# A hybrid SSM, attention and Fourier backbone on eight cores: VectorE does the second of three evictions of each transposed attention map

## The edit

For the 64 long units the second round (512 of the 1280 columns, bank 7) is no longer evicted by ScalarE. VectorE copies it in its own program, behind the diagonal matrix of the same unit and ahead of the maxima of the next iteration. It waits there until the transposes of the second round are done. The short units have one round, and for them no eviction moves.

```diff
@@ ScalarE, at_ev
             for r, b, k0, n in rounds(kind):
+                if r == 1:
+                    continue
                 q.wait_ge("AT", i, r)
                 copy(K.AT[i % 2][:, k0:k0 + n, :]..., K.bank(b)[:, 0:128 * n], "ATv", i, r)
@@ VectorE, attn
+        def at_ev(i):
+            if i >= 2:
+                q.wait_ge("pv", i - 2)
+            for r, b, k0, n in rounds(unit(i)[2]):
+                if r == 1:
+                    q.wait_ge("AT", i, r)
+                    e.tensor_copy(out=K.AT[i % 2][:, k0:k0 + n, :]..., in_=K.bank(b)[:, 0:128 * n]).then_inc(*q.up("ATv", i, r))
@@ VectorE, the loop over the units
             if 1 <= i <= NU:
                 comb(i - 1)
+                at_ev(i - 1)
             if h >= 1 and o == 3:
                 ob(h - 1)
```

More of the change, by code:

```diff
@@ L1407, in comb @@
             e.tensor_scalar_mul(out=K.dg[c][:], in0=K.identb[:], scalar1=K.cmb[:, c:c + 1]).then_inc(*q.up("dg", i))
+        def at_ev(i):
[4 more added lines that the diff above has]
+                    q.wait_ge("AT", i, r)
+                    e.tensor_copy(out=K.AT[i % 2][:, k0:k0 + n, :].rearrange("q t n -> q (t n)"), in_=K.bank(b)[:, 0:128 * n]).then_inc(*q.up("ATv", i, r))
         def var(h):
```

## The computation

```python
def block(qi):
    s = jnp.einsum('bqhmd,bkhmd->bhmqk', qi.astype(F32), kf) * (DH ** -0.5)
    p = jax.nn.softmax(s, axis=-1)
    a = p[:, :, 0] - lam * p[:, :, 1]
    return jnp.einsum('bhqk,bkhe->bqhe', a, vf)
```

## Baseline

| what | value |
|---|---|
| time before, median of 3 (lowest to highest) | 2235.66 us (2224.58 to 2246.36) |
| profiled execution: time, span of its slowest core | 2234.65 us, 2233.1 us |
| spans of the eight cores | 2215.4 to 2233.1 us |
| busy over the span: PE, DVE, ACT | 68%, 54%, 36% |
| busy from 1000 to 1500 us: PE, DVE, ACT | 371.2, 295.6, 355.8 us |
| granted TensorE clock in that stretch, by 50 us | 0.53 to 0.87 |
| row maximum, 1280 wide, from PSUM (DVE, L1393) | 1489 ns |
| exponential, 1280 wide (ACT, L943) | 1325 ns, and 202 ns to read the sum |
| eviction of the transposed map, 512 and 256 wide (ACT, L752) | 597 and 385 ns |

### Its profile

How to read it: one execution, slowest core, us unless ns; L and a number is a source line. 1 busy time by engine, 2 the same in 40 slices (tenths; PEclk the granted TensorE clock), 3 DMA queues, 4 the chain that set the end, 5 groups by cost and what they waited for, 6 DMA issues and landing times.

```text
span 2233.1 us, 27669 instructions; the slowest of 8 cores (2215.4 to 2233.1 us)
## 1 busy us (share of the span) xinstructions
PE 1513.3 (68%) x8668; PEld 797.8 (36%) x8668; DVE 1201.5 (54%) x2478; ACT 803.1 (36%) x1615; POOL 84.0 (4%) x126
## 2 busy tenths in 40 slices
PE   0078877759505600476777777777929999999986
PEld 0044443324204300334544444443414444444432
DVE  1764557657777877355665555564861232111168
ACT  1622222233106200437777666772333331111111
POOL 0000000003000000100000000000000000000000
PEclk9989888969857855687567667667969999999988
DMA  9352253349303100367122122112361110332243
GB/s 164 102 109 59 55 111 116 108 138 193 100 0 90 57 0 0 82 140 119 32 44 50 34 45 44 36 39 67 113 144 20 31 27 20 57 57 39 39 140 123
DMA packets 81184, 164.32 MB, mean 74 GB/s; under 512 B 37448, under 2 KB 43336, under 8 KB 74384
## 3 DMA queue, kind: packets, MB, share of 16 engines
q0 software_dynamic: 23568, 61.82, 18.0%
q1 hardware_dynamic: 57472, 100.73, 14.3%
HBM read 169.37 MB, written 51.79 MB: 99 GB/s over the span
## 4 chain that ended last, share of the span: by engine, by line
PE 42%; DVE 32%; issue 11%; ACT 7%; DMA 6%; DVEq 1%; SPq 0%; ACTq 0%; POOL 0%; POOLq 0%
PE m_ps L706 7%; DVE m_q L1345 5%; DVE m_zz L1343 4%; DVE m_X L1347 4%; PE m_ps L621 4%; PE m_ps L695 4%; PE m_ps L541 3%; DVE m_X L1138 3%; PE m_ps L525 3%; PE m_ps L658 3%; ACT m_Y L752 2%; PE m_ps L542 2%; DVE m_stats L1096 2%; ACT m_X L943 2%; PE m_ps L467 2%
## 5 line engine op out<-in xcount | busy, mean ns | idle before, releaser
L752 ACT ACTIVATE m_Y<-m_ps 128x512 bf16<-128x512 f32 (+3 forms) x368 | 204.2, 571 | 344.2 <-PE m_ps L321 94.6
L1393 DVE TENSOR_REDUCE m_nmx<-m_ps 128x1 f32<-128x1280 f32 (+1 forms) x192 | 217.5, 1134 | 158.8 <-PE m_ps L525 94.2
L943 ACT ACTIVATE m_X<-m_ps,m_nmx 128x1280 bf16<-128x1280 f32 (+1 forms) x192 | 199.6, 1040 | 13.3 <-DVE m_nmx L1393 11.9
L541 PE MATMUL m_ps<-m_identb,m_X 128*128 128x128 bf16 x704 | 134.5, 270 | 84.0 <-DVE m_dg L1407 32.3
L706 PE MATMUL m_ps<-m_X,m_wr 128*128 128x512 bf16 x768 | 175.2, 381 | 2.5 <-DMA m_X<-m_U 2.5
L491 PE MATMUL m_ps<-m_identf,m_X 128*96 128x128 f32 x8 | 2.6, 424 | 230.9 <-DVE m_X L1347 230.3
L525 PE MATMUL m_ps<-m_X 68*128 68x512 bf16 (+1 forms) x384 | 131.0, 466 | 38.5 <-ACT m_X L943 35.5
L1525 DVE SCALAR_TENSOR_TENSOR m_Y<-m_ps,m_bfno,m_X 128x512 bf16<-128x512 f32 x48 | 36.1, 751 | 216.5 <-PE m_ps L706 216.5
L542 PE MATMUL m_ps<-m_dg,m_X 128*128 128x128 bf16 x704 | 139.4, 277 | 0.0
L752 ACT ACTIVATE m_X<-m_ps 128x128 f32<-128x128 f32 (+3 forms) x216 | 86.3, 429 | 134.8 <-PE m_ps L467 37.5
L541 PEld LDWEIGHTS m_ps<-m_identb,m_X 128*128 128x128 bf16 x704 | 84.9, 123 | 132.8 <-issue 132.8
(11 more groups left out here) (184 smaller groups left out, 2637.8 us busy)
## 6 DMA issues: line engine op xcount, KB each, us to landing
m_wr<-wmod POOLq DMA_DIRECT2D x12, 1024.0 KB, 18.7
m_wr<-win_e POOLq DMA_DIRECT2D x12, 1024.0 KB, 12.7
m_X<-xin SPq DMA_DIRECT2D x24, 512.0 KB, 4.9
m_wr<-win_o POOLq DMA_DIRECT2D x8, 1024.0 KB, 16.5
m_wr<-wfno POOLq DMA_DIRECT2D x8, 1024.0 KB, 10.5
nk<-m_X SPq DMA_DIRECT2D x24, 256.0 KB, 2.2
nv<-m_Y SPq DMA_DIRECT2D x24, 256.0 KB, 3.0
zs<-m_Y SPq DMA_DIRECT2D x16, 384.0 KB, 2.3
```

The source lines that it names most:

```text
L541: e.matmul(po, lhsT=K.Pm[i % 2][0][:, ks], rhs=K.identb[:], start=True, stop=False)
L752: e.activation(out=out, in_=in_, func=AF.Copy, scale=scale).then_inc(*q.up(*label))
L943: e.activation(out=K.Pm[i % 2][m][:, 0:n], in_=K.bank(3 * m, 3)[:, 0:n], func=AF.Exp, bias=K.nmx[:, c:c + 1], scale=1.0, accum_out=K.Z[:, ...
L1393: e.reduce_max(out=K.nmx[:, c:c + 1], in_=K.bank(3 * m, 3)[:, 0:256 if kind else 1280], axis=AX.X, negate=True).then_inc(*q.up("nm", i, m))
```

## On the chip

Change in run time: +2.2%.

The changed kernel takes 2281.02 us (median of 4 runs, 2278.93 to 2291.41) against 2231.58 us; the ratio is 1.0216, 95% interval 1.0179 to 1.0253, so it is slower; whether by more than 2% the interval leaves open. Executions in which the cores of one die ran at a lower granted clock than the others occurred with every kernel but the changed one; they are left out of all ratios, and spans and traces are of executions without that.

What follows compares the result with a forecast made beforehand. Long units were taken as bound by ScalarE at the high clock (5.00 us) and TensorE at the low (6.13). Adding 38 to 64 us for the ring and some 10 for scaling, less perhaps 20 for clock, it predicted 2275 us (2242 to 2302).

Steps and rivals of the forecast that it cites:

- the ring: Long attention units: two transpose rounds, copy, first maximum, exponential, next first scores, next transposes; 0.6 us more at high clock, 1.0 at low.
- Each term: Long unit: copy 0.69 us, first maximum 1.49, exponential 1.33, first scores 0.71 high or about 1.25 low, hand-overs some 0.3.
- the 1.2 and 2.2 us that are named for the transposes: Second transpose round ready after the diagonal matrix: about 1.2 us at the high clock (estimated from matmuls), 2.2 at the low.
- the side of the exponential and the first scores: Long unit: next transposes come in TensorE's order only behind exponential (1.33 us) and first scores (0.71 high, about 1.25 low).
- The count: Attention: the added time per long unit taken over 64 units, making 38 to 64 us.
- its relief: ScalarE in 64 long units: some 0.6 us less each; with TensorE nearly always at high clock, helps cancel the ring, about 2225 us.
- The scaling of a head's output: VectorE, once a head: 1.75 us that now adds to the ring too, some 10 us.
- The clock: Attention stage: a TensorE that waits more is granted the high clock for more of it, giving back perhaps 20 us.
- the ring's 38 to 64: Attention: 0.6 us (high clock) to 1.0 us (low clock) more per long unit over 64 units, in us.

## Afterwards

### Why the prediction was right, and which of its terms were not

The main cause of the loss is the place of the copy in VectorE's order. VectorE stands behind the diagonal matrix until two rounds of transposes are done, then copies, and only then takes the maxima on which the next transposes hang: over the first maximum, the exponential and the first scores, and over the second maximum and the next diagonal matrix. This closed chain is called the ring here. With that wait and an operation of the same length, and all evictions left on ScalarE, the kernel took 1.0237 times the time before (interval 1.0213 to 1.0261); the changed kernel took 1.0216 times (1.0179 to 1.0253). With the same copies made one step later, behind the first maximum, it took 1.0003 times (0.9992 to 1.0014).

- **The ring was right in kind, and at the high clock in size.** The forecast was 0.6 us more for a long unit at the high clock and 1.0 at the low one. Where VectorE has nothing else to do in the ring (in the first head), a unit went from 4.98 to 5.65 us at the high clock and from 6.11 to 6.79 at the low one, 0.67 and 0.68 us. But units wholly at the high clock were rare: of the 48 intervals from one diagonal matrix to the next that hold long units alone, none was under 6.2 us on the slowest core, and two other cores have one each at about 5.65.
- **At the low clock the ring was put too long, and one side of it was left out.** Forecast at 7.1 us, it measured 6.79. Each term was counted whole, but the first maximum starts 0.61 us after the copy starts, not 0.69, and the transposes 1.02 us after the first scores start, not 1.25. (With the 1.2 and 2.2 us that are named for the transposes the terms add up to 5.7 and 7.3, not to 5.6 and 7.1.) In a later head 7.12 us does occur, but by luck: there VectorE has another operation of 0.74 us between the second maximum and the diagonal matrix, and the transposes wait for that matrix. The forecast had only the side of the exponential and the first scores, which comes last at the low clock with nothing else on VectorE. At the high clock too the diagonal matrix comes last: the transposes start 0.51 us after it, against 0.78 where they wait for the scores.
- **The count was too high.** The ring was multiplied by 64 units, though in only 48 of them the maxima behind the wait are those of a long unit. Without the intervals that also hold a head's output scaling, the long units lost 34.0 us in 41 intervals, 0.83 us each in the mean, other operations and changes of clock included.
- **The work as such is not the loss.** The copies add 44.3 us to VectorE, close to the 49 us lost, but an operation of the same length that waits for nothing cost 1.0062 times the time before (1.0031 to 1.0093). VectorE idles 2.46 us ahead of the second maximum at the low clock, and the operation cut this to 1.86 us. The wait without an operation cost 1.0101 times (1.0024 to 1.0178).
- **ScalarE was all but full at the high clock, but its relief was worth nothing.** With the second eviction taken off it and copied by VectorE one step later, the interval stayed 4.98 us. A chain as long as that goes through the first eviction (0.60 us), which frees the bank for the third round of transposes, then the second scores, the second maximum, the diagonal matrix and the next transposes. The third eviction has to wait for the third round and started 1.22 us after the first with and without the second one between them; without it ScalarE idles 0.62 us there. At the low clock, where TensorE sets the pace, intervals of 6.1 us stayed 6.1 us too. So there was nothing to gain at either clock.
- **The scaling of a head's output was close.** "Some 10 us" were forecast on top of the ring. Its seven intervals grew from 5.46 to 8.20 us in the mean, 19.1 us; less 0.83 us each for the ring itself, some 13 us are the scaling's. It takes 1.75 us and stands behind the copy and ahead of both maxima, so it adds to the ring whole.
- **The clock went the other way.** A TensorE that waits more was expected to be granted the high clock for more of the stage, with 20 us given back; no row of the kernel before showed that, and no run does. It was granted 0.67 of full speed between 1000 and 1500 us before and 0.60 after, on the same core. In one long unit of the changed kernel the first scores ran at the high clock (0.70 us) after TensorE had waited 1.43 us for the exponential, and midway through the transposes behind them the clock fell (from 0.22 to 0.31 us a matmul). The ring costs time at either clock without a change of it: 48 times 0.67 us are 32 us, an estimate from the units above. Of the other 21 us of the 53 lost in the 48 intervals the scaling takes some 13; how much of the remaining 8 is the clock's and how much that of VectorE's other operations stays open: no kernel was run that holds the clock.

That the forecast of 2275 us was only 6 us off is in part luck, because errors nearly cancelled: 40 us (48 times 0.83) where the ring's 38 to 64 stood, 13 where 10 stood, and in place of 20 us given back by the clock 9 us given back by the intervals at short units and 4 us added by the rest of the span.

The Trainium skill, page "PSUM — Partial Sum Buffer", section "Engine vs sequencer instructions", says that the queues of ScalarE, VectorE and GpSimd are strictly first in, first out. The traces agree: with a wait and no work added, VectorE's first maximum started 2.48 us after the diagonal matrix instead of at once, though its scores had been done for 1.9 us.

The Trainium skill, page "VectorE: DVE Perf Modes", section on the TRN2 errata, puts a VectorE operation from PSUM to SBUF at 120 cycles and the elements of a partition over a factor of its mode, at 0.96 GHz. With a factor of one that is an estimate of 0.66 us for this copy; the trace has 0.69.

### What to carry to other kernels

Before work is moved to an engine with idle time, ask what it waits for and what stands behind it in that engine's order: a wait holds back everything behind it, and here the same copy cost 2.2% at one place and nothing one step later. Find by the releases which chain sets the interval before you count an engine's busy time as the gain: taking 0.6 us a unit from an engine with little idle time brought nothing, because the eviction moved was not on the chain that is as long. Wait and work tried apart cost 25.9 and 8.9 us in the 48 intervals and together 58.2 (means of eight cores), so parts of a suspected ring have to be tried together too; by the times of the whole kernel, 1.0% and 0.6% against 2.4%, the 95% intervals are too wide to settle that.

### What the runs showed of the hardware that was not expected

The granted clock of TensorE was lower in the kernels with the whole ring. Between 1000 and 1500 us it was 0.67 to 0.70 over the eight cores before, 0.60 to 0.62 with the change and 0.60 to 0.63 with wait and work and no relief of ScalarE, but 0.69 to 0.73 with the copy one step later. With the wait alone it was 0.65 to 0.69 though the 48 intervals lost 25 us, so it doesn't follow the loss evenly. Why it falls with the ring was not tried.
